# Moving search steps of VectorE around the softmax of a sparse-attention stage

**Trace summary.** The page is one execution under the profiler, slowest core; times in us unless marked ns, Lnnn a source line. Parts: engine busy times, 40 slices in busy tenths (PEclk is TensorE's granted clock), DMA queues, the critical chain, the costliest instruction groups (busy, mean ns, idle before and its releaser), DMA issues.

```text
span 2879.8 us, 35666 instructions
## 1 busy us (share of the span) xinstructions
PE 2532.6 (88%) x14451; PEld 1940.8 (67%) x14451; DVE 1497.6 (52%) x3249; ACT 840.8 (29%) x1455; POOL 794.4 (28%) x755
## 2 busy tenths in 40 slices
PE   5997899989687877769989976789999999999998
PEld 5684544467444444447765566689988999998887
DVE  3125656743200000025544999869977878764443
ACT  2114322232100000023432246734333333333332
POOL 0002310100100000010001149735565656633342
PEclk8997989999799999978989987899999999999999
DMA  8224400023799999962104004899999999989995
GB/s 321 115 88 179 176 30 29 30 91 146 288 422 420 423 421 422 422 247 88 59 30 183 30 27 133 261 365 349 371 386 347 381 357 373 386 335 357 346 357 197
DMA packets 192104, 719.00 MB, mean 250 GB/s; under 512 B 32248, under 2 KB 69152, under 8 KB 162752
## 3 DMA queue, kind: packets, MB, share of 16 engines
q1 hardware_dynamic: 128960, 490.15, 43.9%
q0 software_dynamic: 62976, 226.52, 20.6%
HBM read 659.06 MB, written 57.16 MB: 249 GB/s over the span
## 4 chain that ended last, share of the span: by engine, by line
PE 63%; DVE 16%; DMA 12%; ACT 3%; issue 3%; POOL 1%; SPq 1%; POOLq 0%; DVEq 0%; ACTq 0%
PE psum L3288 11%; PE psum L3275 10%; DMA arena<-w 8%; PE psum L1594 5%; PE psum L426 4%; PE psum L929 4%; PE psum L2650 4%; PE psum L2114 4%; PE psum L3237 3%; DVE arena L3424 3%; DVE rounded L3373 2%; PE psum L1601 2%; PE psum L1203 2%; PE psum L1218 1%; PE psum L2265 1%
## 5 line engine op out<-in xcount | busy, mean ns | idle before, releaser
L3288 PEld LDWEIGHTS psum<-rounded,rounded 128*128 128x128 f32 x3072 | 453.1, 189 | 37.2 <-issue 32.6
L3288 PE MATMUL psum<-rounded,rounded 128*128 128x320 f32 x3072 | 463.8, 311 | 12.4 <-ACT arena L3340 9.8
L3275 PEld LDWEIGHTS psum<-rounded,rounded 128*128 128x128 f32 x2880 | 425.8, 189 | 28.2 <-issue 12.0
L3275 PE MATMUL psum<-rounded,rounded 128*128 128x320 f32 x2880 | 434.9, 311 | 8.1 <-DVE rounded L3373 5.1
L3224 POOL DMA_INDIRECT arena<-u_rows,arena x192 | 278.6, 1451 | 259.3 <-DVE arena L3424 150.6
L3314 ACT ACTIVATE rounded<-arena 128x1024 fp32r<-128x1024 f32 x248 | 256.8, 1050 | 267.8 <-PE psum L3288 194.8
L1594 PE MATMUL psum<-arena 128*64 128x256 f32 x2048 | 260.8, 419 | 82.9 <-issue 61.6
L3373 DVE TENSOR_TENSOR rounded<-arena,rounded 128x1024 fp32r<-128x1024 f32 x248 | 302.6, 1220 | 18.4 <-ACT rounded L3314 18.1
L1594 PEld LDWEIGHTS psum<-arena 128*64 128x64 f32 x2048 | 183.3, 152 | 172.5 <-issue 123.7
L3224 POOL DMA_INDIRECT arena<-v_rows,arena x192 | 219.4, 1143 | 237.3 <-PE psum L3237 158.0
L1706 DVE COPY arena<-psum 128x256 f32<-128x256 f32 x32 | 13.6, 425 | 445.4 <-PE psum L1647 445.4
(11 more groups left out here) (453 smaller groups left out, 3336.6 us busy)
## 6 DMA issues: line engine op xcount, KB each, us to landing
arena<-w SPq DMA_DIRECT2D x96, 2048.0 KB, 26.0
arena<-v SPq DMA_DIRECT2D x64, 1024.0 KB
arena<-uT SPq DMA_DIRECT2D x60, 1024.0 KB
arena<-wada SPq DMA_DIRECT2D x12, 2048.0 KB
arena<-wp SPq DMA_DIRECT2D x10, 2048.0 KB
arena<-gd SPq DMA_DIRECT2D x60, 320.0 KB
gd<-arena SPq DMA_DIRECT2D x8, 2048.0 KB, 16.8
xb<-arena SPq DMA_DIRECT2D x1, 12032.0 KB, 42.1
```

Source lines behind the costliest of these rows:

```text
L3275: ins = pe.matmul(PS[:, b, 0:DT], w[:, x, k, :], hv[:, y, :], k == 0 and i == 0, k == 7 and i == 2)
L3288: ins = pe.matmul(PS[:, b, 0:DT], w[:, y, x, :], gg[:, z, :], x == 0 and i == 0, x == 7 and i == 2)
```

**Starting point.**

- median of 3 runs: 2881.57 us (2868.87 to 2883.92)
- profiled execution, its own time: 2881.57 us
- span of that profile: 2879.8 us
- TensorE busy in the span: 2532.6 us (88%)
- VectorE busy in the span: 1497.6 us (52%)
- window 400 to 605 us (most of the sparse stage): TensorE, VectorE busy: 190.4 us, 125.9 us
- mean granted TensorE clock: 0.933

**Task.**

```python
def dsa_attention(q_full, kv_all, q_idx, w_idx, k_idx, pos, topk):   # topk = 128
    ...
    def block(args):
        qf, qi, wi, qc = args
        s_idx = jax.nn.relu(jnp.einsum('bqhd,bkd->bqhk', qi, k_idx))
        score = jnp.einsum('bqh,bqhk->bqk', wi, s_idx).astype(jnp.float32)
        adm = cid[None, :] <= qc[:, None]
        score = jnp.where(adm[None], score, -jnp.inf)
        _, sel = lax.top_k(score, topk)
        valid = cid[sel] <= qc[None, :, None]
        kv_sel = jax.vmap(lambda kv, i: kv[i])(kv_all, sel)
        logits = jnp.einsum('bqhc,bqkc->bqhk', qf, kv_sel).astype(jnp.float32) * scale
        logits = jnp.where(valid[:, :, None, :], logits, -1e30)
        p = jax.nn.softmax(logits, axis=-1)
        return jnp.einsum('bqhk,bqkc->bqhc', p.astype(kv_sel.dtype), kv_sel[..., ROPE_DIM:])
    ...
```

**Patch.** The 16 steps per block stay, eight in each group of heads, but at other places of VectorE's list. Ahead of the probabilities' scaling there are two in place of one. Between the scaling and the first copy of a transposed tile there are five in place of one. None stands between two copies any more. Behind the last copy there is one, in place of six (blocks 0 and 1) or five (block 2, which had one between its two copies). In the last block no search is left, and the calls do nothing.

```diff
@@ -1108,22 +1108,20 @@
                         *D.dv("logits", n, g, h))
                     dv.wait_ge(*D.dv["logits", n, g, h])
                     dv.tensor_reduce(MX[:, h:h + 1], PB[:, h, 0:nk], AX, ALU.max, negate=True).then_inc(*D.dv("max", n, g, h))
-                steps(1)
+                steps(2)
                 for h in range(4):
                     dv.wait_ge(*D.ac["exp", n, g, h])
                     dv.reciprocal(SM[:, h:h + 1], SM[:, h:h + 1]).then_inc(*D.dv("sum", n, g, h))
                     dv.wait_ge(*D.dv["sum", n, g, h])
                     dv.tensor_scalar(PB[:, h, 0:nk], PB[:, h, 0:nk], SM[:, h:h + 1], None, ALU.mult).then_inc(*D.dv("p", n, g, h))
-                steps(1)
+                steps(5)
                 for k in range(1, n + 2, 2):
                     m = 128 if k <= n else 16
-                    if k > 1:
-                        steps(1)
                     if g or n:
                         dv.wait_ge(*(D.pe["latent", n, 0] if g else D.pe["latent", n - 1, 1]))
                     dv.wait_ge(*D.pe["turn", n, g, k])
                     dv.tensor_copy(PTR[0:m, k, :], PS[0:m, 5, :]).then_inc(*D.dv("pt", n, g, k))
-                steps(6 - n // 2)
+                steps(1)
                 before = D.pe["turn", n, g, n + 1]
```

**Effect.** New time over old: 1.0064, so slower.

The changed kernel took 2895.94 us (median of 9 runs, 2883.52 to 2904.55), the kernel before 2880.65 us beside it (9 runs, 2868.87 to 2883.92), 15.3 us less. Over all runs on record, 29 of the changed kernel with a median of 2898.85 us, the ratio is 1.0064, with a 95% interval of 1.0046 to 1.0083: slower by about 18 us (13 to 24 us).

What follows compares the result with a forecast made beforehand. The prediction took TensorE to bound the sparse stage, with slack on VectorE. Copy delays of 22.3 us less a 12.5 us gain made about 10 us slower, plus 1 us allowed: 2892 us, range 2880 to 2904 us.

Steps and rivals of the forecast that it cites:

- its allowance: Behind new TensorE idle stretches of up to 6 us, slow matmuls may follow again: 1 us more.
- Waits removed: At the second group's logits, TensorE's three waits for VectorE, 9.3 us, should go.
- Delay of the copies: Before the first copies: 38.5 us of search, 16.2 us absorbed by VectorE's waits, 22.3 us delaying copies and latent matmuls.
- Clock: Slow logits behind the removed waits should go, 3 us gained; slow matmuls behind new idle stretches, 1 us lost.
- The other side: Later transfers swallow the delay while removed waits count in full: near 2870 us; faster by over 0.5% had chance 0.06.

**Why the prediction was right on the direction and short on the size.**

The prediction said 2892 us, about 10 us slower by its sum and 11 us with its allowance, with a range of 2880 to 2904 us, and gave a slowdown over 0.5% a chance of 0.38 against 0.56 for a change within 0.5%. Measured were 2895.94 us, inside the range, and a ratio of 1.0064 (1.0046 to 1.0083), about 18 us. So the slowdown is most likely over 0.5%, the outcome to which the prediction gave the smaller of these two chances.

**The cause.** TensorE sets the pace of this stage. The stretch in which all moved steps lie, from the first logits of block 0 to the first logits of block 3, grew from 154.20 to 169.86 us, by 15.7 us. The change put five more search steps ahead of VectorE's first copy in each group of heads. Where they are longer than the time that VectorE had been waiting there, TensorE waits for the copy: 18.4 us in all, 6.11 and 5.91 us in the block with the longest steps. In exchange it no longer waits at the logits of the second group of heads, 9.3 us before. That is 9.1 us more idle time. The other 6.5 us of the 15.7 us are the same matmuls run slower, because the granted clock falls behind the new waits. With the move made in the first group of heads alone the stretch took 1.2 us more than before and the kernel's ratio was 0.9994; with the move in the second group alone the stretch took 12.5 us more and the ratio was 1.0046. Behind the second group TensorE goes on with work that VectorE wasn't holding up, so its delay buys nothing.

**Waits removed: right.** The prediction expected TensorE's three waits at the logits of the second group, 9.3 us, to vanish, and they did. (To these it added 3 us of slow matmuls and wrote 12.5 us; the terms give 12.3, and the net of 10 us stays.)

**Delay of the copies: right mechanism, somewhat large.** Ten steps in each block, 38.5 us of search less the 16.2 us that VectorE had been waiting, gave 22.3 us. TensorE waited 18.4 us. Most of the difference is one thing that the sum left out: the prediction said that nothing else could run behind a late copy, but in the two shorter blocks TensorE first multiplied the even tile, which ScalarE had copied, in 1.02 to 1.12 us a group. In these blocks the waits are 3.3 us under the sum, in the longest 0.5 us.

**Clock: the step that failed.** The prediction counted 3 us of slow matmuls as saved and allowed 1 us for new ones, 2 us of gain. Measured was a loss of 6.5 us of TensorE's busy time, 140.70 to 147.21 us for the same instructions. Four waits of 2.7 to 6.1 us (and one of 0.8) stand where three of 3.0 to 3.3 us stood, and the granted clock in the stretches behind the four was 0.77, 0.84, 0.63 and 0.61, that is, TensorE ran for part of each at 1.2 in place of 2.4 GHz. The allowance of 1 us is the term that was far too small: the slow matmuls behind the four waits cost about 8.7 us. (In block 1 TensorE was busy for 53.83 us against 50.23 before, at a clock of 1.00. In block 2 it was 48.30 us against about 43.2, an estimate: the 44.89 us before, less 1.7 us that its slow logits cost.) Of the old slow time, about 3.8 us, only 2.2 us went: block 0 had 2.1 us of it, and 1.6 us were there again behind a wait of 0.83 us. That the idle time is the reason behind the four waits was shown by filling those waits with useless matmuls: the clock behind all four rose to 1.00, blocks 1 and 2 took 8.4 us less, and the kernel's ratio fell from 1.0064 to 1.0014 (0.9995 to 1.0033), although it did more work. The Trainium skill, "TensorE: Matmul & The Clock Gate", Part 1, puts it so: "the default state is throttled, and activity releases the throttle." The trace agrees, with 0.61 behind a wait of 5.91 us and 1.00 when the wait was filled. What made block 0 slow stays open: with the same wait of 0.83 us it ran at full speed in the kernel with the fill, which changed nothing in that block.

The two misses partly cancelled: 3.9 us too much for the waits, 8.5 us too little for the clock, so the stretch lost 15.7 us and not 11. That the sum came so near is in part luck.

**The other side.** The prediction's strongest way to a faster kernel was that later transfers swallow the delay. They didn't: the stretch lost 15.7 us and the kernel about 18 (13 to 24). One profiled execution of the changed kernel had a span only 4.8 us longer, with the full loss in this stretch; spans of single executions spread too widely to judge a change of this size. What lies behind the stretch, 12593 matmuls that no kernel changed, took between 2304.68 us (in that execution) and 2323.37 us in the six traces.

**Slack is the border.** When only as many steps were moved as VectorE's waits held (3.1 us of search into waits of 3.4 and 4.8 us, 1.3 us into 2.4 and 2.6 us), the stretch took 147.76 us in place of 154.20, and TensorE's waits at the logits shrank by the length of the moved steps, 3.05 and 1.28 us. In the kernel's time that gain isn't sure (ratio 0.9984, 0.9963 to 1.0004).

**What to carry to other kernels.**

Background work on an engine that is waited for belongs into that engine's own waits, and no more of it than each wait holds: compare the length of the moved piece with the idle time of that place, size by size, not in sum. A place where the bottleneck engine waits is worth emptying only if the work goes where nobody waits for it. When TensorE is the bottleneck, count each new wait of several microseconds twice, once as idle time and once as the slow matmuls behind it: here about 8.7 us of slow time came behind 17.6 us of waits.

**What the hardware showed that was not expected.**

Whether the clock falls behind a wait of about 3 us is not the same from run to run, nor from place to place. In the kernel before, the wait of 2.99 us was followed by pairs of logits at 1.54 us; with the move in the second group alone, the same wait of 2.99 us was followed by pairs at 0.83 us. Behind a wait of 3.00 us at the logits of block 1 the pairs kept their 0.62 us and the block its clock of 1.00, but behind waits of 2.7 to 2.9 us at the copies of the same block the matmuls were slow each of the four times that one stood in a trace (pairs of logits at 1.28 us, or 8.83 and 9.78 us for a gate projection that takes 7.13 us). So the length of the wait alone doesn't tell. Behind waits of 5.9 to 6.1 us the matmuls were slow each time that one stood in a trace (four times in three kernels: 5.81, 6.06, 4.74 and 5.64 us for eight latent matmuls that take 3.79 us otherwise).
